# One pass over the arriving weights for prompt tiles 1 and 2 and the 16 sample tokens

**Profiler page.** The page is one execution under the profiler, slowest core; times in us unless marked ns, Lnnn a source line. Parts: engine busy times, 40 slices in busy tenths (PEclk is TensorE's granted clock), DMA queues, the critical chain, the costliest instruction groups (busy, mean ns, idle before and its releaser), DMA issues.

```text
span 2208.9 us, 29725 instructions; the slowest of 8 cores (2177.9 to 2208.9 us)
## 1 busy us (share of the span) xinstructions
PE 2032.5 (92%) x10630; PEld 951.7 (43%) x10630; DVE 1331.2 (60%) x2523; ACT 927.1 (42%) x1858; POOL 487.0 (22%) x1087
## 2 busy tenths in 40 slices
PE   4679988789999689999999999999999999999997
PEld 2334343334544344444444444444444444444443
DVE  6767467664656565456754674556654674567455
ACT  3534354334444234443444444434454344434423
POOL 5123021121331232121412122211412132211000
PEclk9868799989999799999999999999999999999998
DMA  8989888878434696434644454335544454334432
GB/s 264 296 254 251 255 264 270 288 257 309 143 135 161 210 319 225 158 134 154 232 144 152 153 200 146 130 118 189 190 153 162 153 189 165 139 123 172 153 124 107
DMA packets 120180, 422.08 MB, mean 191 GB/s; under 512 B 10088, under 2 KB 44992, under 8 KB 105056
## 3 DMA queue, kind: packets, MB, share of 16 engines
q1 hardware_dynamic: 120032, 420.17, 56.4%
HBM read 366.19 MB, written 53.94 MB: 190 GB/s over the span
## 4 chain that ended last, share of the span: by engine, by line
PE 82%; DVE 7%; DMA 6%; ACT 2%; issue 1%; POOL 1%; SPq 0%; POOLq 0%; DVEq 0%; ACTq 0%
PE pF L830 37%; PE pF L805 21%; PE pM L622 10%; PE pM L659 7%; PE pM L753 4%; DMA wug<-wug_s 2%; PE pT L577 1%; DVE wug L537 1%; DVE act L841 1%; PE pT L596 1%; DMA stg<-w_up 1%; DMA slab<-slab_s 1%; DVE slab L537 1%; DMA stg<-w_gate 1%; DVE acc L836 1%
## 5 line engine op out<-in xcount | busy, mean ns | idle before, releaser
L830 PE MATMUL pF<-hT,wug 128*128 128x512 bf16 x4096 | 947.9, 387 | 35.6 <-DVE wug L537 29.1
L830 PEld LDWEIGHTS pF<-hT,wug 128*128 128x128 bf16 x4096 | 400.4, 99 | 517.9 <-issue 48.8
L805 PE MATMUL pF<-wdn,act 128*128 128x512 bf16 (+1 forms) x2112 | 491.3, 388 | 27.1 <-DVE act L841 25.1
L833 ACT ACTIVATE up_sb<-pF 128x512 f32<-128x512 f32 (+1 forms) x288 | 158.4, 550 | 456.1 <-PE pF L830 451.8
L836 DVE SCALAR_TENSOR_TENSOR acc<-up_sb,cvec,acc 128x512 f32<-128x512 f32 (+1 forms) x288 | 207.2, 720 | 233.3 <-ACT acc L835 232.4
L805 PEld LDWEIGHTS pF<-wdn,act 128*128 128x128 bf16 (+1 forms) x2112 | 207.4, 99 | 285.7 <-issue 59.8
L841 DVE TENSOR_TENSOR act<-pF,gl 128x512 bf16<-128x512 f32 (+1 forms) x288 | 181.6, 631 | 145.4 <-ACT gl L840 121.3
L840 ACT ACTIVATE gl<-acc 128x512 bf16<-128x512 f32 (+1 forms) x288 | 167.3, 581 | 189.3 <-DVE acc L838 188.6
L622 PE MATMUL pM<-slab,hT 128*128 128x512 bf16 x960 | 234.9, 393 | 7.6 <-DVE slab L537 5.6
L811 DVE TENSOR_TENSOR f_acc<-f_acc,pF 128x512 f32<-128x512 f32 (+1 forms) x198 | 135.6, 685 | 143.8 <-PE pF L805 143.8
L838 DVE SCALAR_TENSOR_TENSOR acc<-up_sb,cvec,acc 128x512 f32<-128x512 f32 (+1 forms) x288 | 205.5, 714 | 6.0
(11 more groups left out here) (200 smaller groups left out, 1913.0 us busy)
## 6 DMA issues: line engine op xcount, KB each, us to landing
wug<-wug_s SPq DMA_DIRECT2D x256, 512.0 KB, 4.2
slab<-slab_s SPq DMA_DIRECT2D x72, 1024.0 KB, 6.5
wdn<-wdn_s SPq DMA_DIRECT2D x32, 2048.0 KB, 8.9
x_sb<-xp SPq DMA_DIRECT2D x32, 512.0 KB, 10.9
wug_s<-wug SPq DMA_DIRECT2D x32, 512.0 KB, 8.9
yp<-x_sb SPq DMA_DIRECT2D x32, 512.0 KB, 10.0
stg<-w_up SPq DMA_DIRECT2D x24, 512.0 KB, 7.0
stg<-w_gate SPq DMA_DIRECT2D x24, 512.0 KB, 7.9
```

The source lines that it names most:

```text
L805: op("pe", [lambda e, cc=cc, hs=hs, m=m, cols=cols, pd=pd: e.matmul(pd[:m, :], lhsT=act[:, aslot[g * 8 + cc], cols], rhs=wdn[:, cc, hs], s ...
L830: op("pe", [lambda e, k=k, sl=sl, u=u, pp=pp: e.matmul(pp[:, :nt], lhsT=wug[:, sl, u, k, :], rhs=hT[:, k, :nt], start=(k == 0), stop=(k == ...
L833: op("act", lambda e, upv=upv, PU=PU: e.activation(out=upv[:, 2:2 + nt], in_=PU[:, :nt], func=AF.Copy), [RU, RUP], [RUP], c_act(nt))
```

**Starting point.**

| quantity | before |
|---|---|
| time, median of 3 runs | 2225.42 us (2202.02 to 2227.95) |
| span of the profiled execution, core 3, the slowest | 2208.9 us |
| spans of the eight cores | 2177.9 to 2208.9 us |
| mean granted TensorE clock, core 3 | 0.955 |
| TensorE matmuls busy | 2032.5 us (92%) |
| VectorE, ScalarE, GpSimd busy | 1331.2 us (60%), 927.1 us (42%), 487.0 us (22%) |
| DMA | 422.08 MB, mean 191 GB/s |

**Computes.**

```python
def layer(x, pos, chunk, s_ret, c_conv, c_ffn, ...):
    h = rms_norm(x, pre_mix_w)
    p = h @ w_in                                   # 1024 x 3584: q|k|v|g|B|C|hc, 512 each
    q = rotary(q, pos); k = rotary(k, pos) * 128 ** -0.5
    o, s_new = retention_chunkwise(q, k, v, s_ret) # state carried from chunk to chunk
    o = rms_norm(o, ret_norm_w) * jax.nn.silu(g)
    yc, c_conv_new = causal_dwconv(cg * hc, c_conv, conv_w)
    yc = bg * yc
    x = x + rms_norm(jnp.concatenate([o, yc], axis=-1) @ w_out, post_mix_w)
    h2 = rms_norm(x, pre_ffn_w)
    u, c_ffn_new = causal_dwconv(h2 @ w_up, c_ffn, ffn_conv_w)   # 1024 x 4096
    f = (jax.nn.gelu(u, approximate=True) * (h2 @ w_gate)) @ w_down
    x = x + rms_norm(f, post_ffn_w)
    return x, s_new, c_conv_new, c_ffn_new
```

**Change tried.** Tiles 1, 2 and 0 form one group: their mixers share each slab while it is in SBUF, and their FFNs share each chunk. Each float32 weight is thus loaded and cast once for all three, and the bf16 reloads for tiles 2 and 0 go away. Tile 3's mixer follows the joint FFN instead of being spread over tile 2's; from tile 3 on the mixer of the next tile is spread over the FFN as before. The tokens' down projection takes w_down as the stationary operand (256 matmuls with 16 columns in place of 64 with 512) and their convolution is done for eight chunks at a time. Room for the second tile's buffers is made by aliasing (`alias` carries the dependences over). w_down is cast on GpSimd instead of ScalarE; half of the casts of w_up and w_gate go from VectorE to ScalarE. The joint FFN has two more PSUM banks in its rotation. The slabs' order becomes v, q, k, g. The last tile's end is cut into halves.

```diff
     def cast(dst, src, rk, wk, n, scale=None, eng=None):
-        castn[0] += 1
-        if eng == "act":
+        if eng == "pool":
+            op("pool", lambda e: e.tensor_copy(out=dst, in_=src), rk, wk, 1.6)
+        elif eng == "act":
...
                     cast(slab[:, sl, kc, :], sa[:, kk * 512:(kk + 1) * 512], sr + rk, [("slab", sl, kc)], 512, sc,
-                         "act" if kc % 3 == 2 else "dve")
+                         "act" if kc % 2 else "dve")
...
-    def mixer(tl):
+    def mixer(tls):
...
+        for gi, g in enumerate((2, 0, 1, 3)):
+            sl = load_slab(i, g, 70.0 if gi == 0 else (50.0 if gi == 1 else 25.0))
+            for tl in tls:
+                for s in range(tl["ns"]):
+                    if gi == 0:
+                        norm(tl, s)
+                for s in range(tl["ns"]):
...
     def load_ug(i, c):
...
-                        sa, sr = stage_f32(wv[c // 2][:, 4 * kh:4 * kh + 4, :], 524288, 25.0)
+                        sa, sr = stage_f32(wv[c // 2][:, 4 * kh:4 * kh + 4, :], 524288, 45.0)
...
-                                 [("wug", sl, u, kc), ("wug", sl + 1, u, kc)], 256, pfw(kc), "dve")
+                                 [("wug", sl, u, kc), ("wug", sl + 1, u, kc)], 256, pfw(kc), "act" if kc % 2 else "dve")
...
     def load_dn(i, g, cc):
         if i == 0:
-            sa, sr = stage_f32(w_dn_v[g * 8 + cc], 524288, 25.0)
-            cast(wdn[:, cc, :], sa, sr, [("wdn", cc)], 1024, None, "act")
+            sa, sr = stage_f32(w_dn_v[g * 8 + cc], 524288, 45.0)
+            cast(wdn[:, cc, :], sa, sr, [("wdn", cc)], 1024, None, "pool")
...
-    def ffn(tl):
+    def ffn(tls):
...
+        banks = [(pF[k], ("pf", k)) for k in range(4)]
+        if joint:
+            banks += [(pM[k], ("pm", k)) for k in range(2)]
...
+        def down_dec(g):
+            RD = ("pm", 2)
+            op("pe", [lambda e, cc=cc, n=n: e.matmul(pM[2][:, n * 16:(n + 1) * 16], lhsT=wdn[:, cc, n * 128:(n + 1) * 128], rhs=dt_act[g % 2][:, cc, :],
+                                                     start=(g == 0 and cc == 0 and n == 0), stop=(g == 3 and cc == 7), skip_group_check=True)
+                      for cc in range(8) for n in range(8)],
+               [("dt", 4 + g % 2)] + [("wdn", cc) for cc in range(8)], [RD], 64 * 0.027)
...
+        def dec_chunk(c, sl):
+            g, cc = divmod(c, 8)
+            base = 0
+            RD = ("pT",)
+            for u in range(2):
+                o = base + u * 128 + cc * 16
+                op("pe", [lambda e, k=k, u=u, o=o: e.matmul(pTf[:, o:o + 16], lhsT=wug[:, sl, u, k, :], rhs=hT_s[:, k, :], start=(k == 0), stop=(k == 7)) for k in range(8)],
+                   [("hT_s",)] + [("wug", sl, u, k) for k in range(8)], [RD], 8 * 0.027)
...
         for c in range(32):
             g, cc = divmod(c, 8)
             sl = load_ug(i, c)
...
+            for tl in prompts:
...
+                for u, (pp, RR) in enumerate(((PU, RU), (PG, RG))):
+                    op("pe", [lambda e, k=k, sl=sl, u=u, pp=pp, hT=hT: e.matmul(pp[:, :], lhsT=wug[:, sl, u, k, :], rhs=hT[:, k, :], start=(k == 0), stop=(k == 7)) for k in range(8)],
+                       hk + [("wug", sl, u, k) for k in range(8)], [RR], 8 * C_MM)
...
+            if dec:
+                dec_chunk(c, sl)
             if cc == 0 and g > 0:
-                down(g - 1)
+                for tl in prompts:
+                    down(tl, g - 1, False)
+                if dec:
+                    down_dec(g - 1)
...
+    groups = [tiles[:3]] + [[tl] for tl in tiles[3:]]
     wide[0] = True
-    mixer(tiles[0])
+    mixer(groups[0])
     wide[0] = False
...
+    ffn(groups[0])
...
+    mixer(groups[1])
+    for n in range(1, len(groups)):
+        ffn(groups[n])
+        if n + 1 < len(groups):
+            mixer(groups[n + 1])
```

More of the change, by code:

```diff
@@ L68, in add @@
             deps.update(self.readers.get(w, ()))
+        for k in list(reads) + list(writes):
+            if k in self.pend:
+                deps |= self.pend[k]
+        for w in writes:
+            self.pend.pop(w, None)
         for r in reads:
@@ L88, in add, with alias @@
         return idx
+    def alias(self, old, new):
+        deps = set()
+        for k in old:
+            if k in self.last_w:
+                deps.add(self.last_w[k])
+            deps.update(self.readers.get(k, ()))
+            deps |= self.pend.get(k, set())
+        for k in new:
+            self.pend[k] = self.pend.get(k, set()) | deps
     def order(self, span):
@@ L302, in build_program @@
     hc_sb = sb("hc_sb", [128, 2, TT], F32); yc = sb("yc", [128, 2, TT], F32)
-    up_sb = sb("up_sb", [128, 2, TT + 2], F32); acc = sb("acc", [128, 2, TT], F32); gl = sb("gl", [128, 2, TT], BF16)
+    ffb = sb("ffb", [128, 2564], F32)
+    up_sb = ffb[:, 0:1028].rearrange("p (b c) -> p b c", b=2)
+    acc = ffb[:, 1028:2052].rearrange("p (b c) -> p b c", b=2)
+    gl = ffb[:, 2052:2564].bitcast(BF16).rearrange("p (b c) -> p b c", b=2)
+    zB = ffb[:, 0:2056].rearrange("p (j c) -> p j c", j=4)
+    zh = sb("zh", [128, 4, 2], F32); zh_s = sb("zh_s", [128, 4, 2], F32)
+    csS = ffb[:, 2376:2504].rearrange("p (n two i) -> p n two i", n=1, two=2)
     junk = sb("junk", [128, 1024], BF16)
@@ L317, in build_program @@
     stat_f = sb("stat_f", [128, 24], F32)
+    csB = junk.bitcast(F32).rearrange("p (n two i) -> p n two i", n=4, two=2)
+    actf = act.rearrange("p n c -> p (n c)")
+    b4 = lambda q: actf[:, q * 2048:(q + 1) * 2048].rearrange("p (h c) -> p h c", h=4)
+    qT_B, kT_B, kte_B = b4(0), b4(1), b4(2)
+    f_accf = f_acc.rearrange("p a c -> p (a c)")
+    v_B = f_accf[:, 2048:3072].bitcast(BF16).rearrange("p (s c) -> p s c", s=4)
+    gs_B = f_accf[:, 3072:4096].bitcast(BF16).rearrange("p (s c) -> p s c", s=4)
+    f_accA = slab.rearrange("p a k c -> p (a k c)").bitcast(F32).rearrange("p (s c) -> p s c", s=4)
+    zf = z.rearrange("p j c -> p (j c)")
     ptmp = wdn.rearrange("p a c -> p (a c)").bitcast(F32)
@@ L328, in build_program, with dma @@
     pM = [pM01[:, 0:512], pM01[:, 512:1024], ps("pM2", [128, 512], F32)]
[L329 to L332 removed]
+    pTf = ps("pT", [128, 512], F32)
+    pT = pTf.bitcast(BF16)
+    def dma(out, in_, reads, writes, key, nbytes, lead=0.0, stage=None, eng="sp"):
+        P.add(eng, lambda e: e.dma_start(out=out, in_=in_), reads, writes, cost=C_DMA_ISSUE, dma_key=key,
               nbytes=nbytes, lead=lead, stage=stage)
@@ L384, in build_program @@
     op("dve", lambda e: e.tensor_copy(out=cvec[:, 0:108], in_=pF[1][:, 0:108]), [("pf", 1)], [("cv1",)], 0.25)
-    op("dve", lambda e: e.tensor_copy(out=z_s[:, :, 0:2], in_=cvec[:, 108:116].rearrange("p (r j) -> p j r", r=2)),
-       [("cv2",)], [("z_s", j) for j in range(4)], 0.2)
+    op("dve", lambda e: e.tensor_copy(out=zh_s, in_=cvec[:, 108:116].rearrange("p (r j) -> p j r", r=2)),
+       [("cv2",)], [("zh_s", j) for j in range(4)], 0.2)
     op("dve", lambda e: e.tensor_copy(out=halo_s, in_=cvec[:, 116:180].rearrange("p (r c) -> p c r", r=2)),
@@ L485, in build_program @@
         else:
             base = (t - 1) * TT
-            tl = dict(t=t, nt=TT, ns=4, msz=[128] * 4, tab0=1 + (t - 1) * 4,
+            tl = dict(t=t, nt=TT, ns=4, msz=[128] * 4, tab0=1 + (t - 1) * 4, i=max(0, t - 2),
                       xsrc=[xp[base + s * 128: base + (s + 1) * 128, :] for s in range(4)],
[L489 to L496, removed]
+                      ydst=[yp[base + s * 128: base + (s + 1) * 128, :] for s in range(4)], st=0, sx="",
+                      z=z, zk="z", zh=zh, zhk="zh", cs=cs, csk=("cs",), qT=qT, kT=kT, kte=kte, v=v_sb, gs=gs)
@@ L500, in build_program, with xa @@
         tiles.append(tl)
+    def xa(slot):
+        return x_sb[:, slot, :] if slot < 9 else stg[:, slot - 9, :]
     tmpA_b = tmpA.bitcast(BF16)
     RTMP = [("tmpA", b, i) for b in range(2) for i in range(3)]
+    phase = ["M0"]
     def stage_f32(src, nbytes, lead):
-        n = NSTG + 1 + NWUG if wide[0] else NSTG + 1
-        k = nxt("stg", n)
+        k = nxt("stg", 7)
         if k < NSTG:
             ap, res = stg[:, k], [("stg", k)]
[L510 to L513, removed]
+        elif phase[0] == "M0":
+            q = k - NSTG
@@ new lines, in mixer @@
+        first = i == 0
+        for tl in tls:
+            for s in range(tl["ns"]):
+                if first:
+                    ld = {1: 80.0 if s == 0 else 62.0 - s, 2: 44.0 - s, 0: 39.0}[tl["t"]]
+                else:
+                    ld = 30.0 - s
+                m = tl["msz"][s]
+                dma(xa(tl["slots"][s])[:m, :], tl["xsrc"][s], [], [("x", tl["slots"][s])], ("x", tl["slots"][s]), m * 4096, lead=ld)
+            if not first:
+                tab0 = tl["tab0"]
+                dma(cs, rot_s[:, tab0:tab0 + 4], [("rot_s", n) for n in range(tab0, tab0 + 4)], [("cs",)], ("cs",), 4 * 65536, lead=20.0)
@@ L679, in ret_a, with ret_b_part @@
```

(163 more changed lines are left out.)

440 lines of the change are left out of this document (253 added, 187 removed).

**Effect.** New time over old: 0.966, so faster.

| quantity | before | after |
|---|---|---|
| time, median of 4 runs | 2213.72 us (2197.4 to 2227.95) | 2139.27 us (2135.17 to 2140.0) |
| ratio, 95% interval | | 0.966 [0.9555, 0.9765] |
| span of the profiled execution, slowest core | 2208.9 us (core 3) | 2138.6 us (core 0) |
| spans of the eight cores | 2177.9 to 2208.9 us | 2104.2 to 2138.6 us |
| DMA | 422.08 MB | 352.21 MB |

The kernel is 74.5 us faster. The forecast was 2095 us, about 128 us faster: right in direction and inside its range, but the gain is 58% of the one forecast. The forecast started from 2225 us, the median of three runs; with a fourth run the median before is 2213.72 us. The DMA traffic fell by 69.9 MB.

The account below looks back on a forecast made before the run. TensorE was expected to become the bound of the joint FFN. Gains of 153 us less 25 us given back left about 128 us: 2225 - 128 = 2097, say 2095 us, range 2035 to 2155.

Parts of the forecast that it names:

- The first term: First pass over the weights, 100 to 500 us: TensorE wins back 62.5 us of idle and 47.6 us of lost clock.
- what is given back: Joint FFN no longer overlaps the next mixer; tile 3's mixer runs alone: 25 us of TensorE idle estimated.
- The token term: Token tile, 700 to 800 us: saves 25.1 us idle, 9.0 us lost clock; narrower down projection saves 9.1 us.
- The casts: Moving the w_down cast to GpSimd frees ScalarE, which was under half busy; counted as nothing.
- The way to the other side: Serialized chains bind in joint mixer, joint FFN and lone mixer, ending near 2270 us; chance of slower 0.06.

**Why the prediction was right in direction and too large.**

**The main cause.** The kernel got faster because tiles 1 and 2 now use each float32 weight while it is in SBUF. Undoing that alone, in the changed kernel without the sample tokens, took the time from 2059.3 to 2163.4 us: sharing is worth 104 us. Without sharing the DMA engines are 0.95 to 0.98 busy for 400 us and TensorE idles 174.5 of the first 700 us; with it TensorE idles 95.8 us, and from 200 to 500 us, with the up/gate and down matmuls of two tiles, it is 95 to 100% busy. The Trainium skill, page "HBM Reference", section "Specifications (TRN2)", gives about 358 GB/s to a core when both cores of a pair stream. The full queues here moved 286 to 297 GB/s, so the measured rate is lower and the load of the weights longer than that figure would make it.

On the chips of the experiments the kernel went from 2197.3 to 2119.4 us, 78 us less where about 128 were forecast. The largest part of the shortfall is tile 3's mixer: running alone costs it 74 us, where 25 us were put.

**The first term came out near its size, in part by chance.** The prediction summed 62.5 us of idle and 47.6 us of low clock to be won back in the first pass over the weights, 110 us; undoing the sharing cost 104 us, of which 79 us are idle (174.5 - 95.8). The two are not quite the same quantity, because in the run without sharing tile 2's mixer also runs alone. And part of the 47.6 us did not come from waiting. They were read on core 3, whose clock was low: 0.77, 0.81, 0.97 and 0.88 in the four stretches from 100 to 500 us. It stood at 0.81 from 180 to 240 us though TensorE was busy throughout, as in this row:

```profile
200.00:220.00 20.00, 20.00 (x87) 8.74 (x86) 13.30 (x30) 8.89 (x15) 8.09 (x13) 0.81 0.85 235
```

Only core 2 of the same execution was like it. On core 0, as on the other five, the clock was higher:

```profile
100.00:200.00 100.00, 75.83 (x383) 35.57 (x382) 76.44 (x165) 48.50 (x80) 33.53 (x51) 0.90 0.90 272
200.00:300.00 100.00, 88.74 (x468) 42.31 (x467) 67.98 (x179) 50.92 (x105) 20.37 (x38) 0.97 0.92 296
300.00:400.00 100.00, 86.62 (x401) 38.60 (x400) 69.76 (x149) 42.85 (x66) 15.71 (x33) 0.95 0.86 284
400.00:500.00 100.00, 85.99 (x434) 36.33 (x433) 63.08 (x126) 39.32 (x81) 21.68 (x46) 0.90 0.85 282
```

There the same sum gives 62.8 us of idle and 23.2 us of lost clock, 86 us.

**The term that was mis-sized: what is given back.** The prediction put 25 us of idle on tile 3's mixer, which now runs alone, from "a mixer by itself kept TensorE 56% busy". The mechanism was right and the term mis-sized by a factor of three. Leaving that mixer out took the changed kernel from 2119.4 to 1976.2 us, 143 us (one run); leaving out the next tile's mixer, which is spread over an FFN, took it to 2050.7 us, 69 us. Running alone thus costs 74 us, and the profile shows it: in the 147 us in which this mixer runs, from 616 to 763 us, TensorE idles 58.0 us and loses 16.9 us to a mean clock of 0.81. The 25 us do not follow from the 56% either. Had that share been applied to the 69 us that a mixer costs when it is spread, the term would have been 69 / 0.56 - 69 = 54 us of idle, and the low clock that goes with such holes would still have been missing. The 56% is also another mixer's: tile 1's, in the first 100 us, while the float32 weights arrive.

**The token term was too large.** The prediction counted 25.1 us of idle, 9.0 us of lost clock and 9.1 us of narrower matmuls, 43 us. Leaving the tokens out saved 82 us in the kernel before and 60 us in the changed one, so 22 us were gained. The idle and the clock of their own stretch did go, and their down projection did fall, by 11.2 us where 9.1 was forecast. But the prediction charged nothing for putting the tokens into the joint pass: with them the joint FFN starts at 232.8 us on core 0 and at 224.5 us on core 3, without them at 204.1 us on core 7, so 20 to 29 us later. The narrow matmuls themselves are cheap: 64 of them took 1.59 us, 24.8 ns each. The Trainium skill, page "TensorE: Matmul & The Clock Gate", section "Wait — 56ns, not 53.3ns?", puts a floor of about 25 ns on the distance between matmuls however few columns they have. The trace agrees with it.

**A part that was not counted.** The later tiles gained too. TensorE from 900 to 2100 us, in the kernel before without tokens and then in the changed one without tokens and sharing:

```profile
900.00:2100.00 1200.00, 1173.31 (x5924) 549.55 (x5921) 711.13 (x1174) 507.88 (x962) 249.65 (x551) 0.99 0.44 158
```

```profile
900.00:2100.00 1200.00, 1197.16 (x6089) 563.97 (x6088) 714.55 (x1194) 521.40 (x992) 262.83 (x587) 1.00 0.47 160
```

The idle fell from 26.7 to 2.8 us. Before, 20.6 us of it stood ahead of w_down matmuls that waited for the last activation. Splitting the last group is worth about 10 us in the time (2129.3 us with only the split undone, against 2119.4) and 7.6 us in this idle (10.4 us in that run). The other 16 us go without the split as well. Whether they came with the mixer's new order or with the new schedule was not taken apart.

**The sum.** On the chips of the experiments: 104 us from sharing, 22 us from the tokens, 26 us from the rest, less 74 us for the lone mixer, make 78 us, which is 2197.3 - 2119.4. The 26 us are what is left over, so the sum closes by construction: without tokens the changed kernel with sharing undone took 2163.4 us and the kernel before 2115.5 us, 48 us more, of which the lone mixer is put at 74. That it costs as much there was not measured. The idle that vanished from the later tiles, 24 us, is about as large as the 26. So against the forecast of 128 us the first term brought 6 us less, the tokens 21 us less, the lone mixer cost 49 us more, and 26 us came that were not counted.

**The casts.** That w_down is cast on GpSimd was counted as nothing, and it brought nothing: with w_down back on ScalarE and all of w_up and w_gate back on VectorE the kernel took 2113.2 us against 2119.4 us.

**The way to the other side.** The prediction's slow case let chains of dependent work bind: a joint mixer of 250 us, a joint FFN of 480 us at 80% busy, a lone mixer of 135 us and 1390 us of later tiles, which add up to 2255 us and not to the 2270 us it named. In the profile after, the joint mixer took 233 us and the lone mixer 147 us, near it; the joint FFN took 383 us (233 to 616 us), with TensorE 93 to 99% busy from 200 to 500 us, and that is where the case failed.

**What to carry to other kernels.**

Letting two tiles share weights as they arrive paid here where the traffic was full and TensorE waited, and the idle time and low clock of that pass gave the order of the gain. Read the clock on several cores before it goes into a sum. But ask what the merged stage used to hide: a stage that loses its partner costs its whole chain of loads, norms and evictions, here 143 us instead of 69. Price it from its dependences, not from an average busy share, and charge small work for joining a stage that has nothing to overlap it.

**What was not expected of the hardware.**

On the slowest core of the profiled run, core 0, the granted clock was 0.80 from 200 to 300 us though TensorE was 93% busy there, and 0.89 in the next 100 us at 99% busy. They are not just mixtures of its two levels, 1.2 and 2.4 GHz. In each 20 us from 260 to 360 us the clock is 0.81, with TensorE 99% busy, and then it rises with TensorE as busy as before:

```profile
340.00:360.00 20.00, 19.81 (x134) 9.24 (x135) 0.71 (x1) 5.68 (x10) 3.27 (x5) 0.81 0.06 19
360.00:380.00 20.00, 19.90 (x133) 9.68 (x135) 15.50 (x27) 13.22 (x27) 6.41 (x15) 0.99 0.89 262
```

The up/gate matmuls show it one by one (least, median, most ns): 437 ns each in this time, 379 ns each at a clock of 1.00.

```profile
L1018 PE MATMUL pF<-hT,wug x137: 422/437/438, 259.6 to 315.6; 128*128 128x512 bf16 x137
L1018 PE MATMUL pF<-hT,wug x188: 376/379/380, 399.7 to 498.8; 128*128 128x512 bf16 x188
```

Core 3 of the same execution had a clock of 0.97 with TensorE as busy:

```profile
200.00:300.00 100.00, 92.44 (x591) 44.16 (x590) 78.26 (x139) 61.88 (x121) 31.40 (x69) 0.97 0.71 223
```

Cores 0, 1, 6 and 7 were at 0.80 or 0.81 in this stretch and ended at 2125.4 to 2138.6 us; cores 2 to 5 were at 0.97 or 0.98 and ended at 2104.2 to 2114.0 us. By these spans some 20 us of this execution's time, that of its slowest core, go with the lower clock; that is an estimate. In the kernel before, cores 2 and 3 were the ones at 0.80 or 0.81. What sets this clock, and why on some cores only, is not shown here.
